# Long convolution: both intermediate spectra in one SBUF buffer, regrouped by SBUF-to-SBUF transfers

## What was changed

`au_stage`, the DRAM buffers `a_u` and `z`, and `z_in` go. One SBUF buffer `az` of 128 partitions x 32 x 512 floats (64 KB in each partition) takes the result of the first stage. For each group of four frequencies, eight transfers on SyncE's queue each read one partition of `az` (64 KB) and write it as 32 partitions of 2 KB of `fft_in`; after the way back, eight transfers on GpSimd's queue each write 32 partitions of `z_stage` into one partition of `az`, over the row that is no longer needed. The last stage reads `az` in place, in the order of channel tiles instead of residue groups, and the branch is stored by channel tile as each one is ready. `fft_in` has three slots instead of two. The first stage runs its matmuls in pairs, one on each half of TensorE's rows, from two halves of `u_in`. The loops are unrolled.

```diff
...
-FFT_ORDER = [("filter", 0)] + [x for j in range(1, 8) for x in (("filter", j), ("inv", j - 1))] + [("inv", 7)]
+FFT_RING = 3
...
     at[0] = phase
     b.dft_u = put("dft_u", [P])
     b.dft_last = put("dft_last", [F1])
-    b.u_in = put("u_in", [2, 4 * HYW])
-    b.au_stage = put("au_stage", [2, 4 * HYW])
-    b.fft_in = put("fft_in", [2, 4, HYW])
-    b.fft_c = put("fft_c", [2, 4, P + F1])
+    b.az = put("az", [T2, HYW])
+    b.fft_in = put("fft_in", [FFT_RING, 4, HYW])
+    b.fft_c = put("fft_c", [FFT_RING, 4, P + F1])
     b.fft_h = put("fft_h", [2, HYW])
     b.fft_y = put("fft_y", [2, HYW])
     b.z_stage = put("z_stage", [2, 4, HYW])
-    b.z_in = put("z_in", [2, 8, HYW])
     b.x0_t = put("x0_t", [4, SEQ])
+    b.u_in = b.z_stage
     at[0] = phase
...
         sp.wait_ge(q, 16 * (8 + NCH * (P1_BLOCKS + P3_BLOCKS) + E * MOE_BLOCKS) // RING)
+def fft_full(what, j):
+
+    return FULL2 + 32 + (max(2 * j, 1) if what == "filter" else min(2 * j + 3, 2 * F1))
+
+
+def fft_landed(g):
+
+    return 160 * (g // FFT_RING + 1)
+
+
 def sync_convolution(sp, b, s, d, t):
+
+    def load_group(g):
+        q = g % FFT_RING
+        sp.dma_start(b.fft_in[F1:P, q], d.a_h.rearrange("(f c) t h -> f (c t) h", c=2)[4 * g:4 * g + 4].rearrange("f r h -> r f h")).then_inc(s.fft_in[q], 16)
+        sp.dma_start(b.fft_c[:, q], t["fft_tables"][g // 2, :, g % 2]).then_inc(s.fft_in[q], 16)
+
+    def regroup(g):
+        q = g % FFT_RING
+        for k in range(4):
+            for c in range(2):
+                row = 8 * g + 2 * k + c
+                sp.dma_start(b.fft_in[c * T2:(c + 1) * T2, q, k], b.az[row:row + 1]).then_inc(s.fft_in[q], 16)
     sp.wait_ge(s.phase_end, 8)
     sp.dma_start(b.dft_u[0:F1], t["c_dft_h"][0:F1]).then_inc(s.tables2, 16)
+    sp.dma_start(b.dft_u[F1:P], t["c_dft_h"][0:F1]).then_inc(s.tables2, 16)
     sp.dma_start(b.dft_last, t["dft_last"]).then_inc(s.tables2, 16)
-    for g in range(8):
-        if g >= 2:
-            sp.wait_ge(s.main_full, FULL2 + 4 * (g - 1))
-        sp.dma_start(b.u_in[0:F1, g % 2, :].rearrange("p (a c) -> p a c", a=4),
-                     d.u[1:SEQ + 1].rearrange("(a b) c -> a b c", b=T2)[:, 4 * g:4 * g + 4, :]).then_inc(s.u_in[g % 2], 16)
-    sp.dma_start(b.x0_t, d.x0.rearrange("j p t -> p j t")[:, :, 1:SEQ + 1]).then_inc(s.x0_in, 16)
-    for q in s.au_out:
-        sp.wait_ge(q, 64)
-    rows = lambda a: a.rearrange("(f c) t h -> f (c t) h", c=2)
-    with sp.Fori(0, 8) as i:
-        for h in range(2):
-
-            sp.wait_ge(s.main_full, i * 16 + (FULL2 + 32 - 16 + FFT_ORDER.index(("inv", 4 * h + 3)) + 1))
-            at = bass.ds(i * 8 + 4 * h, 4)
-            sp.dma_start(b.fft_in[0:F1, h], rows(d.a_u)[at].rearrange("f r h -> r f h")).then_inc(s.fft_in[h], 16)
-            sp.dma_start(b.fft_in[F1:P, h], rows(d.a_h)[at].rearrange("f r h -> r f h")).then_inc(s.fft_in[h], 16)
-            sp.dma_start(b.fft_c[:, h], t["fft_tables"][i, :, h]).then_inc(s.fft_in[h], 16)
-    for q in s.z_out:
-        sp.wait_ge(q, 128)
+    u = d.u[1:SEQ + 1].rearrange("(a b) c -> a b c", b=T2)
     for g in range(4):
         if g >= 2:
-            sp.wait_ge(s.aux_full, 48 + 64 + 4 * (g - 1))
-        sp.dma_start(b.z_in[:, g % 2], d.z.rearrange("f (c t) h -> (f c) t h", c=2)[:, 8 * g:8 * g + 8, :]).then_inc(s.z_in[g % 2], 16)
+            sp.wait_ge(s.main_full, FULL2 + 8 * (g - 1))
+        for half in range(2):
+            sp.dma_start(b.u_in[half * F1:(half + 1) * F1, g % 2], u[:, 8 * g + 4 * half:8 * g + 4 * half + 4, :]).then_inc(s.u_in[g % 2], 16)
+    for g in range(FFT_RING):
+        load_group(g)
+    sp.dma_start(b.x0_t, d.x0.rearrange("j p t -> p j t")[:, :, 1:SEQ + 1]).then_inc(s.x0_in, 16)
+    sp.wait_ge(s.main_free, FREE2 + 32)
+    for g in range(16):
+        if g >= FFT_RING:
+            sp.wait_ge(s.main_full, fft_full("inv", 4 * (g - FFT_RING) + 3))
+            load_group(g)
+        regroup(g)
 def pool_program(nc, pool, b, s, d, t, out):
...
     for n in (0, 2):
         pool.dma_start(d.br[NCH, n], d.br[NCH - 1, n]).then_inc(s.br_copied, 16)
-    for g in range(8):
-        pool.wait_ge(s.main_free, FREE2 + 4 * g + 4)
-        pool.dma_start(d.a_u[:, 4 * g:4 * g + 4, :].rearrange("p a b -> p (a b)"), b.au_stage[:, g % 2, :]).then_inc(s.au_out[g % 2], 16)
-    with pool.Fori(0, 8) as i:
-        for h in range(2):
-            pool_wait(pool, s, s.main_free, i * 16 + (FREE2 + 32 + FFT_ORDER.index(("inv", 4 * h + 3)) + 1))
-            pool.dma_start(d.z[bass.ds(i * 8 + 4 * h, 4)].rearrange("f r h -> r f h"), b.z_stage[0:F1, h]).then_inc(s.z_out[h], 16)
-    pool.wait_ge(s.aux_free, 48 + 64 + 16)
-    for c in range(NCH):
-        pool.dma_start(d.br[c, 1].rearrange("p (j t) -> p j t", j=4), b.x0_t[:, :, c * CH:(c + 1) * CH]).then_inc(s.hb_out, 16)
-    pool.dma_start(d.br[NCH, 1].rearrange("p (j t) -> p j t", j=4), b.x0_t[:, :, (NCH - 1) * CH:]).then_inc(s.hb_out, 16)
-    pool.wait_ge(s.hb_out, 16 * (NCH + 1))
+    for g in range(16):
+        pool.wait_ge(s.main_free, fft_full("inv", 4 * g + 3) + FREE2 - FULL2)
+        for k in range(4):
+            for c in range(2):
+                row = 8 * g + 2 * k + c
+                pool.dma_start(b.az[row:row + 1], b.z_stage[c * T2:(c + 1) * T2, g % 2, k]).then_inc(s.z_out[g % 2], 16)
+    for j in range(4):
+        pool.wait_ge(s.aux_free, 48 + 64 + 4 * j + 4)
+        for c in [*range(NCH), NCH]:
+            last = min(c, NCH - 1)
+            pool.dma_start(d.br[c, 1, :, j * CH:(j + 1) * CH], b.x0_t[:, j, last * CH:(last + 1) * CH]).then_inc(s.hb_out, 16)
+    pool.wait_ge(s.hb_out, 16 * 4 * (NCH + 1))
     pool.wait_ge(s.br_copied, 32)
     pool.drain().then_inc(s.phase_end, 1)
     pool.wait_ge(s.phase_end, 12)
...
         pe.wait_ge(s.aux_free, aux.value(-2))
         return b.aux[(aux.n - 1) % 2]
-    pe.wait_ge(s.tables2, 32)
-    for t2 in range(T2):
-        g = t2 // 4
-        pe.wait_ge(s.u_in[g % 2], 16 * (g // 2 + 1))
-        pe.matmul(next_main(), b.dft_u[0:F1], b.u_in[0:F1, g % 2, t2 % 4 * HYW:(t2 % 4 + 1) * HYW], start=True, stop=True
-                  ).then_inc(s.main_full, 1)
-    with repeat(pe, 8, [(main, 16), (aux, 8)]) as i:
-        for j in range(9):
-            if j < 8:
-                h = j // 4
-                if j % 4 == 0:
-                    pe.wait_ge(s.fft_in[h], i * 48 + 48)
-                pe.matmul(next_aux(), b.fft_c[0:F1, h, j % 4, 0:P], b.fft_in[0:F1, h, j % 4, :], start=True, stop=True).then_inc(s.aux_full, 1)
-                pe.matmul(next_main(), b.fft_c[F1:P, h, j % 4, 0:P], b.fft_in[F1:P, h, j % 4, :], start=True, stop=True).then_inc(s.main_full, 1)
-            if j >= 1:
-                k = j - 1
-                m = next_main()
-                pe.wait_ge(s.aux_free, aux.value(-1 if j < 8 else 0))
-                pe.matmul(m[0:F1], b.fft_c[:, k // 4, k % 4, P:P + F1], b.fft_y[:, k % 2, :], start=True, stop=True).then_inc(s.main_full, 1)
+    pe.wait_ge(s.tables2, 48)
     for g in range(4):
-        pe.wait_ge(s.z_in[g % 2], 16 * (g // 2 + 1))
-        for ct in range(4):
+        pe.wait_ge(s.u_in[g % 2], 32 * (g // 2 + 1))
+        for k in range(4):
+            for half in range(2):
+                rows = slice(half * F1, (half + 1) * F1)
+                pe.matmul(next_main(), b.dft_u[rows], b.u_in[rows, g % 2, k, :], start=True, stop=True).then_inc(s.main_full, 1)
+    for j in range(F1 + 1):
+        if j < F1:
+            q = j // 4 % FFT_RING
+            if j % 4 == 0:
+                pe.wait_ge(s.fft_in[q], fft_landed(j // 4))
+            pe.matmul(next_aux(), b.fft_c[0:F1, q, j % 4, 0:P], b.fft_in[0:F1, q, j % 4, :], start=True, stop=True).then_inc(s.aux_full, 1)
+            pe.matmul(next_main(), b.fft_c[F1:P, q, j % 4, 0:P], b.fft_in[F1:P, q, j % 4, :], start=True, stop=True).then_inc(s.main_full, 1)
+        if j >= 1:
+            k = j - 1
+            m = next_main()
+            pe.wait_ge(s.aux_free, aux.value(-1 if j < F1 else 0))
+            pe.matmul(m[0:F1], b.fft_c[:, k // 4 % FFT_RING, k % 4, P:P + F1], b.fft_y[:, k % 2, :], start=True, stop=True).then_inc(s.main_full, 1)
+    for q in s.z_out:
+        pe.wait_ge(q, 128 * 8)
+    for ct in range(4):
+        for g in range(4):
             o = next_aux()
             for t in range(8):
-                mm = pe.matmul(o[:, t * F1:(t + 1) * F1], b.z_in[:, g % 2, t, ct * P:(ct + 1) * P], b.dft_last, start=True, stop=True)
+                mm = pe.matmul(o[:, t * F1:(t + 1) * F1], b.az[:, 8 * g + t, ct * P:(ct + 1) * P], b.dft_last, start=True, stop=True)
             mm.then_inc(s.aux_full, 1)
     pe.drain().then_inc(s.phase_end, 1)
     pe.wait_ge(s.phase_end, 12)
...
         act.activation(o, b.main[free.n % 4][0:rows], ACT.Copy).then_inc(s.main_free, 1)
         free.step()
-    for t2 in range(T2):
-        g = t2 // 4
-        if t2 % 4 == 0 and g >= 2:
-            act.wait_ge(s.au_out[g % 2], 16 * (g // 2))
```

(54 more changed lines are left out.)

## What the kernel has to compute

```python
def hyena_branch(p, conv_w, conv_b, filt_k, bias):
    ...
    x0, x1, v = jnp.split(p, 3, axis=-1)
    u = (x1 * v).astype(jnp.float32)
    n = 2 * L
    uf = jnp.fft.rfft(u, n=n, axis=1)
    kf = jnp.fft.rfft(filt_k, n=n, axis=0)
    y = jnp.fft.irfft(uf * kf[None], n=n, axis=1)[:, :L]
    y = y + u * bias.astype(jnp.float32)
    return x0 * y.astype(p.dtype)
```

## Where the time went without the edit

| | us |
|---|---|
| time, median of 3 runs (lowest to highest) | 3687.67 (3686.16 to 3689.72) |
| the profiled execution, its own time | 3683.98 |
| its span in the trace | 3682.4 |
| first stage: L1155 begins, ends | 1009.6, 1064.6 |
| second stage: first L1163 begins, last L1169 ends | 1083.0, 1246.2 |
| last stage: L1175 begins, ends | 1258.1, 1313.0 |
| branch stored (last store landed) | 1330.6 |

### One profiled run, no edit

The page is one execution under the profiler, slowest core; times in us unless marked ns, Lnnn a source line. Parts: engine busy times, 40 slices in busy tenths (PEclk is TensorE's granted clock), DMA queues, the critical chain, the costliest instruction groups (busy, mean ns, idle before and its releaser), DMA issues.

```text
span 3682.4 us, 49276 instructions
## 1 busy us (share of the span) xinstructions
PE 3249.6 (88%) x17134; PEld 2655.7 (72%) x17134; DVE 1847.5 (50%) x2641; ACT 1399.5 (38%) x2016; POOL 280.8 (8%) x400
## 2 busy tenths in 40 slices
PE   4658888888678769999999999756999999999997
PEld 1347777777422468878788788656999999999996
DVE  6336565656302233443433434356666666666774
ACT  3343233333134222332322323543444454444654
POOL 1100000000000010010000100100000010000021
PEclk7879999999859769999999999657999999999998
DMA  3652324242377553353442532613676666667895
GB/s 118 245 210 78 130 79 132 80 131 77 101 225 191 173 215 97 111 176 96 144 144 96 195 97 94 227 66 121 200 212 215 197 204 212 207 200 233 302 299 182
DMA packets 162039, 599.43 MB, mean 163 GB/s; under 512 B 18990, under 2 KB 19566, under 8 KB 156574
## 3 DMA queue, kind: packets, MB, share of 16 engines
q1 hardware_dynamic: 114352, 406.26, 33.9%
q0 software_dynamic: 47568, 191.59, 16.1%
HBM read 495.01 MB, written 104.86 MB: 163 GB/s over the span
## 4 chain that ended last, share of the span: by engine, by line
PE 73%; DMA 9%; DVE 7%; issue 6%; ACT 3%; POOL 1%; POOLq 0%; SPq 0%; DVEq 0%; ACTq 0%
PE psum L838 21%; PE psum L840 21%; PE psum L839 21%; DMA fft_c<-in_fft_tables_dram 2%; PE psum L1175 1%; DMA hT_scratch<-h_stage 1%; PE psum L1155 1%; PE psum L1163 1%; PE psum L1169 1%; DMA acc_scratch<-x_res 1%; DMA piece<-br_scratch 1%; PE psum L1026 1%; PE psum L1132 1%; ACT w_hi L1191 1%; DMA decay<-in_decay_dram 1%
## 5 line engine op out<-in xcount | busy, mean ns | idle before, releaser
L1501 DVE TENSOR_TENSOR w_lo<-w_raw,w_hi 128x1024 fp32r<-128x1024 f32 x664 | 811.9, 1224 | 718.2 <-ACT w_hi L1191 709.2
L1191 ACT ACTIVATE w_hi<-w_raw 128x1024 fp32r<-128x1024 f32 x664 | 698.1, 1052 | 374.5 <-PE psum L840 349.7
L838 PE MATMUL psum<-h_lo,w_hi 128*128 128x512 f32 x1408 | 565.9, 402 | 66.5 <-DVE h_lo L1601 35.5
L838 PE MATMUL psum<-xin_lo,w_hi 128*128 128x256 f32 x2048 | 582.7, 285 | 9.1 <-DVE w_lo L1501 7.5
L840 PE MATMUL psum<-xin_hi,w_lo 128*128 128x256 f32 x2048 | 582.0, 284 | 0.0
L839 PE MATMUL psum<-xin_hi,w_hi 128*128 128x256 f32 x2048 | 579.5, 283 | 0.0
L839 PE MATMUL psum<-h_hi,w_hi 128*128 128x512 f32 x1408 | 561.8, 399 | 0.0
L840 PE MATMUL psum<-h_hi,w_lo 128*128 128x512 f32 x1408 | 561.1, 398 | 0.0
L838 PEld LDWEIGHTS psum<-xin_lo,w_hi 128*128 128x128 f32 x2048 | 389.2, 190 | 10.4 <-DVE w_lo L1501 7.7
L839 PEld LDWEIGHTS psum<-xin_hi,w_hi 128*128 128x128 f32 x2048 | 389.1, 190 | 0.6
L840 PEld LDWEIGHTS psum<-xin_hi,w_lo 128*128 128x128 f32 x2048 | 388.0, 189 | 0.0
(11 more groups left out here) (316 smaller groups left out, 4452.4 us busy)
## 6 DMA issues: line engine op xcount, KB each, us to landing
w_raw<-in_moe_blocks_dram SPq DMA_DIRECT2D x380, 512.0 KB, 4.1
w_raw<-in_p_blocks_dram SPq DMA_DIRECT2D x260, 512.0 KB, 3.5
piece<-br_scratch POOLq DMA_DIRECT2D x30, 512.0 KB, 5.9
hT_scratch<-h_stage POOLq DMA_DIRECT2D x5, 2048.0 KB, 13.1
h_raw<-hT_scratch POOLq DMA_DIRECT2D x20, 512.0 KB, 6.0
piece<-hT_scratch POOLq DMA_DIRECT2D x20, 512.0 KB, 8.6
x_in<-in_x_dram POOLq DMA_DIRECT2D x16, 512.0 KB, 5.3
decay<-in_decay_dram POOLq DMA_DIRECT2D x8, 1024.0 KB, 9.3
```

The source lines that it names most:

```text
L838: pe.matmul(o, a[0], c[1], start=first, stop=False)
L1191: act.activation(b.whi[slot], b.raw[slot], ACT.Copy).then_inc(s.hi_ready, 1)
L1501: dve.tensor_tensor(b.wlo[slot], b.raw[slot], b.whi[slot].bitcast(F32), ALU.subtract).then_inc(s.w_ready, 1)
```

## A guess before measuring

The prediction took the kernel, where the change acts, to be bound by a chain, not by one engine. Its terms, 158 + 5 - 27 - 10 = plus 126 us on 3687.67, gave about 3810 us, range 3730 to 3960.

## Measured

The edit cost 4.1% of the run time.

| | before | after |
|---|---|---|
| time, median | 3688.63 us (4 runs) | 3837.06 us (4 runs; 3829.36 to 3846.02) |
| ratio, 95% interval | 1 | 1.0407 [1.0391, 1.0424] |
| span in the trace | 3682.4 us | 3830.2 us |
| first stage begins | 1009.6 | 1011.9 |
| first stage ends (last matmul) | 1064.6 | 1037.1 |

The account below looks back on a forecast made before the run.

Parts of the forecast that it names:

- The second stage grows from 162 to 320 us: Second stage: eight single-partition loads and stores per group cost about 20 us if reads and writes overlap, plus 158 us.
- 2.2 us per transfer: Second stage: landing time of the trace's narrowest store, taken for each 64 KB transfer; eight make at least 17.6 us per group.
- The first stage loses 27 us: First stage: TensorE, 54.35 of 55 us busy, needs about half in pairs on both row halves; some 27 us go.
- What follows the first stage lasts at least as long as before: After the first stage: the 7.90 us wait for the `a_u` store goes; first regrouping and load take at least as long.
- The last write adds 5 us before the last stage: Between second and last stage: the last write into `az` adds some 5 us.
- Storing the branch by channel tile saves 10 us: End of the branch: only a quarter of the last store stays exposed, so about 10 of 13.57 us go.
- The prediction's case for 3950 us: Second stage: if reads and writes hinder each other, it grows further, taking the kernel towards 3950 us.
- The strongest way to the other side: Second stage: eight transfers overlap freely, a group takes about 8.5 us, 162 becomes 136, kernel about 3620 us; faster 0.12.

## Afterwards

### Why the prediction was right

The main cause of the slowdown is that each regrouping transfer touches one partition of `az`, and bytes pass there at some 30 GB/s. With the same 256 transfers of 64 KB touching 32 partitions on both sides, which leaves the regrouping out, the kernel took 3608.94 us instead of 3837.06, and the second stage 136 us instead of 322; with the partitions left as they are and the bytes halved (all but the first 24 reads), 3685.61 and 195 us. The kernel before took 3688.63 us. The prediction was 3810 us in a range from 3730 to 3960, by this mechanism. Its sum came to 126 us more, where 148 were measured. Its points, with the changed kernel against the kernel before:

- *The second stage grows from 162 to 320 us, as a group of eight narrow transfers takes about 20 us and reads and writes overlap.* It grew from 162 to 322 us, 20.1 us per group. The size was right, and so was the overlap: with only the writes narrow the stage took 342 us and with only the reads narrow 270 us, so the two do not add up, and narrow writes alone are enough for the whole growth. The way to the size was luck. The 2.2 us per transfer is the landing time of a store of 2 KB, 16 bytes in each of 128 partitions, so small but not narrow; the other store of that size took 8.9 us. That figure was a latency and agrees with 64 KB at 30 GB/s (2.2 us) by chance: halving the bytes took 8 us off a group, which a latency would not give back. Nor is a group simply eight transfers and the loads, as the sum had it: in the changed kernel two groups' writes moved 0.98 MB in 28 us, 35 GB/s, and for most of the following 12 us the write queue stood empty while reads and loads for the next groups moved.
- *The first stage loses 27 us as its matmuls run in pairs on both row halves.* It went from 55 to 25 us.
- *What follows the first stage lasts at least as long as before.* It went from 18.4 to 28.2 us: the first group of reads was issued by 1042.3 and landed 22.9 us later. "At least" was right, but the sum had no term for these 10 us. With all transfers wide the wait was still 19.6 us, so the narrow reads of neighbouring rows account for some 9 of the 10.
- *The last write adds 5 us before the last stage.* This is the term that was mis-sized. The wait went from 13.0 to 31.1 us, plus 18. When the last matmul ended at 1387.7 us, 0.71 MB, about eleven of the last 16 narrow writes, had still to move, and they took until about 1412 us at 30 GB/s. With both sides wide the same wait was 6.5 us, with only the writes narrow 22.9 us.
- *Storing the branch by channel tile saves 10 us.* From the last matmul to the landed store: 17.6 us before, 7.1 after.

In sum: 2.3 us (later start) - 30 + 10 + 160 + 18 - 10 = 150 us up to the stored branch, for 126 forecast; 147.8 us in the whole span. The two waits, 10 and 13 us above their terms, make nearly all of the difference.

The prediction's case for 3950 us, that reads and writes hinder each other, did not come about in the length of the stage: with both narrow it was no longer than with the writes alone. The strongest way to the other side, at 3620 us, was that the transfers overlap freely. The run with wide transfers shows that figure to be a fair price of everything else in the change, 3608.94 us; the condition did not come true, because single-partition transfers do not overlap freely: even with the eight rows of a group four partitions apart, a group took 17.1 us, against 8.5 us with wide transfers.

The writes alone at the end of the second stage ran at 30 GB/s over the 24 us in which packets moved. The Trainium skill, page "SBUF — State Buffer", section "Door 1: The DMA port swizzle", puts four neighbouring partitions behind one port and reports 27.6 GB/s for them. The trace agrees roughly; by that map the eight neighbours of a group lie on two ports, which may be where the little above comes from, but no run shows it. By its map the rows of the run with rows four partitions apart lie on eight ports, and the stage fell only from 322 to 273 us; so the map gives the direction, while the rate of the stage stayed far below eight ports' worth.

What stays open: which other partitions share with one; how much of the longer stage with narrow writes than with narrow reads (342 and 270 us) lies in the pauses of the write queue; and what fills the last 6 us of the wait before the last stage, in which no data moved. The experiments other than the one with wide transfers are single runs; the differences that carry the argument, from 49 to 186 us of a stage, are far above the 17 us by which the runs of the changed kernel differ.

### What to carry to other kernels

A transpose of partitions by SBUF-to-SBUF transfers saves the way through DRAM, but its price was set here by the narrower side: 322 us for the stage with one partition on one side, 136 us with 32 on both. Count the partitions that each transfer touches and price its bytes at one partition's rate, some 30 GB/s here, before counting the bytes that DRAM no longer carries. A window in which the DMA engines are busy all the time at half the former throughput (here 1.02 at 90 GB/s, where it was 0.69 at 185) is the mark of it. And when a queue becomes the limit, its backlog also stands before the next stage that needs everything landed: price that wait with the whole queue, not with one transfer.

### What was not expected of the hardware

- The stage depends on the direction, the rate of one partition hardly does. With only the reads narrow the 16 groups took 270 us, with only the writes narrow 342 us. But while narrow transfers were all that moved, writes went at 30 GB/s (changed kernel, 0.71 MB in 24 us) and reads at 28 GB/s (only the reads narrow, 0.11 MB in the 4 us from 1225 to 1229). The narrow writes came in bursts: with only them narrow, 0.01 MB was written from 1156 to 1164 us while the other queue moved 1.26 MB.
- A narrow write on one queue delays wide transfers of another: wide reads of 64 KB landed in 33.8 us beside narrow writes and in 6.2 us beside wide ones.
- Eight transfers in place of one are cheap when they are wide: the second stage, at 136 us, was shorter than the 162 us of the kernel before.
- The pairs on both row halves were granted a clock of 0.76 in the first stage, where single matmuls on half the rows had 0.50 through 55 us, with TensorE busy for 21 of 26 us in the one and 54 of 55 in the other. 0.50 is the lower level, 1.2 GHz; the pairs ran at 0.58 in their first 7 us, 0.91 in the next 7, 0.54 in the 6 us after a wait for a load, and 1.00, which is 2.4 GHz, in the last 6.
